# Blocked 32 by 32 products in the triangular inverse of a hybrid RWKV-7 decoder layer

### Which function is being tuned?

```python
def step(state, inp):
    r_t, w_t, k_t, v_t, a_t, b_t = inp
    sa = jnp.einsum('bhvk,bhk->bhv', state, a_t)
    state = (state * w_t[:, :, None, :] + sa[..., None] * b_t[:, :, None, :]
             + v_t[..., None] * k_t[:, :, None, :])
    return state, jnp.einsum('bhvk,bhk->bhv', state, r_t)
...
h = (jax.nn.sigmoid(gate_r) * (y_r @ w_br_rwkv[l])
     + jax.nn.sigmoid(gate_m) * (y_m @ w_br_moba[l]))
x = x + h @ w_out[l]
xn = rms_norm(x, norm_ffn_g[l])
x = x + hier_moe(xn, w_grp[l], b_grp[l], w_exp[l], b_exp[l], w_gate[l], w_up[l], w_down[l])
```

### What does the change do?

At the levels before the last, the products leave out the quarters of a 64 by 64 matrix that lie off the diagonal: each is made of two products of 32 by 32, on four diagonal blocks of TensorE's array, over the two halves j. The last level works on the one off-diagonal block of 32 by 32. The quarters of the four banks that no product writes are zeroed once by VectorE ahead of level 0, and `grow` still adds whole tiles, except at the last level, where it adds only the one block. The masks of levels 1 to 4 and the four key masks move from VectorE to GpSimd.

```diff
@@ -454,6 +454,23 @@
             for w, lo, hi in ((w1, 0, 64), (a1, 64, 128), (g1, 128, 256)):
                 pool.dma_start(WL[:, :, lo:hi], w[0].rearrange("(k p) n -> p k n", p=P)).then_inc(s["lora_w"], 16)
 
+
+            def level_mask(L, b):
+                pool.wait_ge(s["t1"], 2 * L + b - 1)
+                pool.tensor_tensor(NT[:, 4 * b:4 * b + 4], GR[:, 4 * b:4 * b + 4, :, 0, :],
+                                   bcast(bcast(masks[:, L + 1, 0:C], 1, 2), 1, 4), ALU.mult).then_inc(s["nt"], 1)
+
+            def key_mask(ct):
+                v = GR[:, 2 * ct:2 * ct + 2, :, 2:4, :].rearrange("p h e y i -> p (h e) (y i)")
+                pool.tensor_tensor(v, v, bcast(causal, 1, 4), ALU.mult).then_inc(s["gsel"], 1)
+
+            pool.wait_ge(s["gcb"], 4)
+            pool.wait_ge(s["gck"], 4)
+            pool.wait_ge(s["nt"], 2)
+            for L in range(1, LAST + 1):
+                level_mask(L, 0)
+                level_mask(L, 1)
+                key_mask(L - 1)
 
             pool.wait_ge(s["ylo"], 2)
             for j in range(4):
@@ -995,16 +1012,9 @@
                     ins = dve.scalar_tensor_tensor(out=t_, in0=t_, scalar=gain, in1=v, op0=ALU.mult, op1=ALU.mult)
                 ins.then_inc(s["qkn"], 1)
 
-            def level_mask(L, b):
-                if L >= 1:
-                    dve.wait_ge(s["t1"], 2 * L + b - 1)
+            def first_mask(b):
                 dve.tensor_tensor(NT[:, 4 * b:4 * b + 4], GR[:, 4 * b:4 * b + 4, :, 0, :],
-                                  bcast(bcast(masks[:, L + 1, 0:C], 1, 2), 1, 4), ALU.mult).then_inc(s["nt"], 1)
-
-            def key_mask(ct):
-                dve.wait_ge(s["gck"], 2 * (ct // 2) + 2)
-                v = GR[:, 2 * ct:2 * ct + 2, :, 2:4, :].rearrange("p h e y i -> p (h e) (y i)")
-                dve.tensor_tensor(v, v, bcast(causal, 1, 4), ALU.mult).then_inc(s["gsel"], 1)
+                                  bcast(bcast(masks[:, 1, 0:C], 1, 2), 1, 4), ALU.mult).then_inc(s["nt"], 1)
 
             qk_norm(0, qb, gqk[:, 0:1])
             qk_norm(1, kb, VT[:, V_KG:V_KG + 1])
@@ -1022,34 +1032,35 @@
                     dve.tensor_tensor(gram_part(b, q, 0), banks[q][:, :].rearrange("p (c e n) -> p c e n", c=2, e=2),
                                       bcast(bcast(causal, 1, 2), 1, 2), ALU.mult).then_inc(s["gcb"], 1)
                 dve.wait_ge(s["gcb"], 2 * b + 2)
-                level_mask(0, b)
+                first_mask(b)
             for b in range(2):
                 v = XX[:, 4 * b:4 * b + 4].rearrange("p h e x i -> p (h e) x i")[:, :, 1, :]
                 link(dve.tensor_tensor(v, GR[:, 4 * b:4 * b + 4, :, 0, :].rearrange("p h e i -> p (h e) i"),
                                        bcast(masks[:, 0, 0:C], 1, 8), ALU.mult))
                 dve.tensor_tensor(v, v, bcast(id64, 1, 8), ALU.add).then_inc(s["x0"], 1)
+            dve.wait_ge(s["gck"], 4)
+            for i in (1, 2, 4, 5):
+                ins = dve.memset(banks[i][:, :], 0.0)
+            ins.then_inc(s["zb"], 1)
 
             def grow(L, b):
                 n = 2 * L + b
                 dve.wait_ge(s["dx"], n + 1)
-                x = slice(0 if L < LAST else 1, 2)
                 for i in range(2):
-                    v = XX[:, 4 * b + 2 * i:4 * b + 2 * i + 2].rearrange("p h e x i -> p (h e) x i")[:, :, x, :]
-                    d = banks[3 * b + 1 + i][:, :].rearrange("p (n x i) -> p n x i", n=4, x=2)[:, :, x, :]
-                    ins = dve.tensor_tensor(v, v, d, ALU.add)
+                    v = XX[:, 4 * b + 2 * i:4 * b + 2 * i + 2].rearrange("p h e x i -> p (h e) x i")
+                    d = banks[3 * b + 1 + i][:, :].rearrange("p (n x i) -> p n x i", n=4, x=2)
+                    if L < LAST:
+                        ins = dve.tensor_tensor(v, v, d, ALU.add)
+                    else:
+                        for r in (slice(0, 32), slice(C, C + 32)):
+                            ins = dve.tensor_tensor(v[r, :, 1, 32:C], v[r, :, 1, 32:C], d[r, :, 1, 32:C], ALU.add)
                 ins.then_inc(s["xx"], 1)
 
             for L in range(LAST + 1):
                 hmax(L)
-                if L < LAST:
-                    level_mask(L + 1, 0)
-                    level_mask(L + 1, 1)
                 grow(L, 0)
                 hnorm(L)
                 grow(L, 1)
-                if L < 2:
-                    key_mask(2 * L)
-                    key_mask(2 * L + 1)
                 if L in LEVEL_LO:
                     pre_lo(dve, LEVEL_LO[L])
 
@@ -1580,6 +1591,13 @@
                         pe.wait_ge(s["tok"], 2 * i + a + 1)
                     to_tokens(src, a, 6 + a).then_inc(s["tokT"], 1)
 
+            def blocks(L):
+
+                for cp in range(2):
+                    for lo, hi in ((0, 0), (32, 32)) if L < LAST else ((0, 32),):
+                        for j in range(2):
+                            yield cp, j, slice(C * j + lo, C * j + lo + 32), slice(C * j + hi, C * j + hi + 32), lo, hi
+
             for L in range(LAST + 1):
                 for b in range(2):
                     n = 2 * L + b
@@ -1592,10 +1610,10 @@
                         pe.wait_ge(s["gcb"], 4)
                         pe.wait_ge(s["gck"], 4)
                     for u in range(4):
-                        for cp, j, half in halves():
+                        for cp, j, k_, m_, lo, hi in blocks(L):
                             h, o = 4 * b + u, C * (2 * u + cp)
-                            ins = pe.matmul(banks[3 * b][half, o:o + C], NT[half, h, cp, :], XX[half, h, cp, 0, :],
-                                            start=True, stop=True)
+                            ins = pe.matmul(banks[3 * b][m_, o + lo:o + lo + 32], NT[k_, h, cp, hi:hi + 32],
+                                            XX[k_, h, cp, 0, lo:lo + 32], start=True, stop=True)
                     ins.then_inc(s["t1"], 1)
                     if b == 0 and L >= 1:
                         turn(L - 1)
@@ -1603,14 +1621,17 @@
                 for b in range(2):
                     n = 2 * L + b
                     pe.wait_ge(s["t1c"], n + 1)
+                    if n == 0:
+                        pe.wait_ge(s["zb"], 1)
                     for u in range(4):
-                        for cp, j, half in halves():
+                        for cp, j, k_, m_, lo, hi in blocks(L):
                             h = 4 * b + u
                             o, c0 = banks[3 * b + 1 + u // 2], P * (2 * (u % 2) + cp)
                             if L < LAST:
-                                pe.matmul(o[half, c0:c0 + C], XX[half, h, cp, 1, :], T1[half, h, cp, :], start=True, stop=True)
-                            ins = pe.matmul(o[half, c0 + C:c0 + P], T1[half, h, cp, :], XX[half, h, cp, 1, :],
-                                            start=True, stop=True)
+                                pe.matmul(o[m_, c0 + lo:c0 + lo + 32], XX[m_, h, cp, 1, hi:hi + 32], T1[m_, h, cp, lo:lo + 32],
+                                          start=True, stop=True)
+                            ins = pe.matmul(o[k_, c0 + C + hi:c0 + C + hi + 32], T1[m_, h, cp, lo:lo + 32],
+                                            XX[m_, h, cp, 1, hi:hi + 32], start=True, stop=True)
                     ins.then_inc(s["dx"], 1)
                     if b == 0 and L >= 1:
                         values(L - 1)
```

More of the change, by code:

```diff
@@ L98, in build @@
             "consts consts2 w_first gain vecs vecs2 lora_w lora2 biasc xre "
-            "rms0 xsn vecT gmixT gmix xT xnT xhi xlo xmix "
+            "rms0 xsn vecT gmixT gmix zb xT xnT xhi xlo xmix "
             "hi lo_d half projev "
```

### What does the profiler show before the change?

How to read it: one execution, slowest core, us unless ns; L and a number is a source line. 1 busy time by engine, 2 the same in 40 slices (tenths; PEclk the granted TensorE clock), 3 DMA queues, 4 the chain that set the end, 5 groups by cost and what they waited for, 6 DMA issues and landing times.

```text
span 752.1 us, 16052 instructions
## 1 busy us (share of the span) xinstructions
PE 601.6 (80%) x7336; PEld 460.9 (61%) x7336; DVE 263.3 (35%) x492; ACT 179.4 (24%) x304; POOL 35.5 (5%) x61
## 2 busy tenths in 40 slices
PE   3999998999999999998768767776767677557655
PEld 2979987888899998675434444444445444333333
DVE  4977967955366763424101000100010001000101
ACT  5347655333454354210000000000000000000000
POOL 4000000000004000000000000000000000000000
PEclk9999999999999999999978897898889888988898
DMA  9864630300855697799999999999999999999993
GB/s 284 273 195 159 206 113 3 114 3 4 342 218 181 221 375 316 313 429 425 421 427 425 425 421 428 426 423 424 425 427 424 425 426 426 421 425 427 424 420 114
DMA packets 38129, 240.23 MB, mean 319 GB/s; under 512 B 2812, under 2 KB 8156, under 8 KB 21676
## 3 DMA queue, kind: packets, MB, share of 16 engines
q1 hardware_dynamic: 34328, 233.62, 76.5%
q10 hardware_dynamic: 2756, 4.23, 1.8%
q0 software_dynamic: 976, 1.33, 0.7%
HBM read 238.11 MB, written 2.63 MB: 320 GB/s over the span
## 4 chain that ended last, share of the span: by engine, by line
PE 45%; DMA 43%; DVE 7%; issue 3%; SPq 1%; ACT 1%; DVEq 0%
PE bank L1382 22%; DMA ring<-in_w_up_dram 21%; DMA ring<-in_w_gate_dram 10%; PE bank L1860 8%; DMA reg<-in_w_gate_dram 6%; DMA reg<-in_w_up_dram 5%; PE bank L1886 2%; PE bank L1852 2%; DMA ring<-in_w_in_dram 1%; SPq L398 1%; PE bank L1597 1%; PE bank L1895 1%; DVE ring L1039 1%; PE bank L1443 1%; DVE wl L296 1%
## 5 line engine op out<-in xcount | busy, mean ns | idle before, releaser
L1860 PE MATMUL bank<-ring,reg 128*32 128x256 f32 x1248 | 133.9, 495 | 63.8 <-issue 29.6
L1860 PEld LDWEIGHTS bank<-ring,reg 128*32 128x32 f32 x1248 | 71.4, 141 | 101.8 <-issue 91.8
L1382 PE MATMUL bank<-xs,wh 128*128 128x256 f32 x640 | 118.9, 288 | 2.9 <-DVE xs L831 2.9
L1268 DVE TENSOR_TENSOR slab<-bank,reg 64x256 f32<-64x256 f32 x32 | 13.7, 427 | 281.4 <-ACT reg L764 281.3
L1382 PEld LDWEIGHTS bank<-xs,wh 128*128 128x128 f32 x640 | 101.0, 194 | 5.1 <-issue 4.2
L1382 PE MATMUL bank<-xs,wl 128*128 128x256 f32 x320 | 91.0, 284 | 0.0
L1860 PE MATMUL bank<-slab,reg 128*32 128x256 f32 x576 | 62.5, 504 | 31.0 <-DMA slab<-in_w_up_dram 12.1
L764 ACT ACTIVATE reg<-bank 64x256 f32<-64x256 f32 x32 | 12.0, 376 | 293.2 <-PE bank L1860 293.2
L296 DVE TENSOR_TENSOR wl<-ring,wh 128x2048 fp32r<-128x2048 f32 x28 | 63.9, 2290 | 18.8 <-ACT wh L291 18.4
L1860 PEld LDWEIGHTS bank<-slab,reg 128*32 128x32 f32 x576 | 32.6, 143 | 51.2 <-issue 47.3
L1382 PEld LDWEIGHTS bank<-xs,wl 128*128 128x128 f32 x320 | 61.9, 194 | 0.0
(11 more groups left out here) (326 smaller groups left out, 835.9 us busy)
## 6 DMA issues: line engine op xcount, KB each, us to landing
ring<-in_w_up_dram SPq DMA_DIRECT2D x20, 2048.0 KB, 38.8
ring<-in_w_down_dram SPq DMA_DIRECT2D x20, 2048.0 KB, 41.3
ring<-in_w_gate_dram SPq DMA_DIRECT2D x19, 2048.0 KB, 42.4
ring<-in_w_in_dram SPq DMA_DIRECT2D x9, 2048.0 KB, 8.3
slab<-in_w_up_dram SPq DMA_DIRECT2D x9, 2048.0 KB, 38.4
slab<-in_w_down_dram SPq DMA_DIRECT2D x9, 2048.0 KB, 41.8
slab<-in_w_gate_dram SPq DMA_DIRECT2D x9, 2048.0 KB, 41.4
reg<-in_w_gate_dram SPq DMA_DIRECT2D x4, 2048.0 KB, 43.0
```

The costliest lines, as they stand in the source:

```text
L1268: dve.tensor_tensor(hb, gu_bank[b][64:128, 0:256], sg, ALU.mult).then_inc(s["h"], 1)
L1382: ins = pe.matmul(bank_ap, stat[a], mov[b], start=(first and i == 0 and fresh), stop=(last and i == 2), skip_group_check=True)
L1860: ins = pe.matmul(gu_bank[b][32 * j:32 * j + 32, 0:256], xt[k], w[:, k, 256 * (j % 2):256 * (j % 2) + 256], start=(k == 0), stop=(k == KD ...
```

### How long did it take before?

| what | value |
|---|---|
| median of three runs | 755.24 us |
| profiled execution | 753.95 us |
| its span in the trace | 752.1 us |
| TensorE matmul busy | 601.6 us (80%), 7336 records |
| VectorE busy | 263.3 us (35%) |
| GpSimd busy | 35.5 us (5%) |
| first product of the inverse starts | 124.2 us |
| last product of the inverse ends | 164.7 us |
| granted TensorE clock from 124.2 to 190.6 us | 1.00 of full speed |

### What happened to the run time?

New time over old: 1.022, so slower.

The changed kernel takes 771.05 us (769.58 to 773.45, four executions) against 755.96 us for the kernel before on the same chip: a ratio of 1.022, 95% interval 1.0197 to 1.0244. It is slower by 15.1 us, and the forecast was 754.0 us within 749.5 to 758.5. The profiled execution took 773.45 us with a span of 771.6 us.

The account below looks back on a forecast made before the run. The prediction took the inverse's levels, one TensorE chain with VectorE close by, to bound the kernel. About +0.5 us for levels 0 to 3 and -1.7 us for the last summed to -1.2 us: 754.0 us, range 749.5 to 758.5.

Parts of the forecast that it names:

- the levels lie on the path to the end: Inverse, five levels, 124.2 to 164.7 us: one TensorE chain follows up to the experts, so any gain or loss reaches the end.
- VectorE and TensorE stand close together: Inverse: level 2 is VectorE's, 8.89 of 9.00 us busy; level 3 TensorE's, 8.80 us against VectorE's 6.08.
- at most 0.2 us a level from the masks: Early levels of the inverse: masks of 0.6 us leave VectorE, but TensorE close behind limits the gain to 0.2 us each.
- The pace of the small products: Levels 0 to 3: twice the records at perhaps 17 ns each, changing levels by -0.1 to +0.5 us, together about +0.5.
- The strongest way to be slower: Levels 0 to 3: fetching holds records to 25 ns, 3 us more a level, about 765 us; slower by over 0.3%: 0.20.
- The last level: Last level of the inverse: four groups of 32 records go from 1.1 to 0.55 us, less some waiting, about -1.7 us.
- The masks and memsets: Inverse: GpSimd's masks, some 1.2 us each, 3.7 us a level, end inside a level; four memsets fit VectorE's first-score wait.

### Why was the prediction wrong?

**The main cause.** The changed kernel has twice as many TensorE instructions in levels 0 to 3 of the inverse, and TensorE uses them faster than new ones arrive. It issued 128 matmul records of the small blocks in 1.46 us, 11 ns each; with their weight loads those are the 256 instructions of one 16 KB piece of the instruction queue, and such pieces began to arrive only every 3.4 to 4.2 us, once 7.0 us apart. TensorE stood still seven times, for 1.1 to 2.9 us at a time, 13.1 us in all; the inverse grew by 15.1 us (40.4 to 55.5 us) and the kernel with it (755.96 to 771.05 us). The Trainium skill says the same of the pieces, in Runtime: NRT & Kernel Launch, Instruction fetch mechanics: blocks of 16 KiB with 256 instructions, fetched while the engine runs, at a cost that is mostly hidden. The traces agree on the size (14 packets and 0.23 MB in the queue between 124 and 180 us, and 1536 records more for 6 pieces more) and not on the hiding: 13.1 us stood open here.

**What shows it.** Between two stops TensorE executed 256 instructions or exactly two or three times as many, and none of the six stops inside a row of products has a semaphore to wait for. With each small block streaming 64 columns instead of 32 the kernel took 771.93 us, and with 128 columns 771.54 us: up to four times the work of the array is free, because it only fills the gaps. At 128 columns the blocks themselves took 27 ns a record, 3.4 us for 128 matmuls and their loads; that is as long as a piece takes to come, and the gaps had gone but for one of 1.5 us. With levels 0 to 3 put back to whole 64 by 64 products, half the instructions, the kernel took 751.8 us (0.9951 of before, 0.9922 to 0.9979). Twice the instructions are not dear by shortage alone: the 64 by 64 products of the kernel before, cut into two of 32 columns each, never ran short, took 31 ns a record and made the inverse 65.4 us long (779.27 us in its fastest execution, 805 to 810 us in three others).

**What bounds the kernel there.** The forecast held that the levels lie on the path to the end and that VectorE and TensorE stand close together in them. Both are right: what the inverse gained or lost stood in the total (15.1 us more in both in the changed kernel, 2.9 us less in both with small blocks at the last level alone), and the masks moved alone gave 753.32 us, ratio 0.9972 (0.9943 to 1.0), from an inverse 1.6 us shorter. The forecast of at most 0.2 us a level from the masks was too low; the middle levels went from 9.0 to 8.5 us.

**The pace of the small products: the step that failed.** The forecast took 18 ns a record from two short rows of 32 and 62 records, lowered it to 17 ns, and called it the pace of issue for all 384 records of a level. It was wrong both ways. Those rows streamed 64 columns through larger blocks; the new records issue at 11 ns at the full clock. And a long row of them is held by the supply, at 27 ns or more (3.5 us or more for 128). A row of 32 or 62 records cannot show that: in the changed kernel TensorE executed about 180 matmuls and their loads at full pace before it stopped for the first time, 2.9 us after the first. Doubling the instructions should have been priced as pieces: some 405 records and as many loads are 3.2 pieces a level, at 3.5 us about 11 us, against the 9 us of before. Measured were 9.1, 14.4, 11.3 and 13.8 us.

**The other side.** The strongest way to be slower was named rightly, 25 ns a record "because fetching cannot keep up", with 3 us more in each of four levels and 765 us. It was given a chance of 0.20 and lay outside the range. Its cause is the one that was found. Measured was 3.7 us more a level on average (48.6 against 33.8 us for four), and the 1.7 us that the rival still won at the last level were lost too. One of the gaps, 2.9 us at 143.6 us, and one of 1.5 us in the run with 128 columns, came while or just after a weight load of 2 MB held the DMA engines at 400 GB/s; that this load delays the instruction pieces is likely, but no run moved it away.

**The last level.** The forecast took 1.7 us off there, from half the length of its records. That is borne out in kind: the run with small blocks at that level alone had an inverse 1.4 us shorter and took 1.5 us less than the one with moved masks alone; a group of 32 records took 0.62 to 0.69 us, not 0.55. In the changed kernel it was given back: the level took 6.84 us at a mean clock of 0.63, after 6.60 us before.

**The clock.** No step of the forecast spoke of it. It fell to 0.50 inside the second gap and stood there for most of the inverse. By the Trainium skill (TensorE: Matmul & The Clock Gate, What's actually happening) idleness throttles this clock and activity releases it, which fits the order seen here, gap first. It is not the main cost: with 128 columns it was 1.00 through four levels and the time was the same, and with 64 columns a level at full clock took 11.97 us. In that run with 64 columns the pieces also came no closer together than in the changed kernel (3.8 and 3.7 us on average, without the long distance at the weight load). An estimate from the pieces (four levels of 3.2 pieces at 3.5 us, 45 us) leaves about 4 of the 48.6 us to the clock, the delayed piece and the larger distances together. Whether blocks of 32 columns would keep the full clock if instructions were never short stays open: leaving out half of the products lowered it too, but there TensorE waited for VectorE. Behind the inverse, the profiled execution of the changed kernel lost another 4 us that the medians do not show.

**The masks and memsets.** As forecast, GpSimd's masks (mostly 1.25 us each, one of 2.0 us) end inside a level, and the four memsets, 2.11 us, end at 126.5 us, before VectorE takes up the first score at 126.8 us.

### What carries over to other kernels?

Count the instructions of a stage as well as its array work: in this stage TensorE never sustained more than one matmul with its weight load per 27 ns over a long row, with blocks of 32 by 32 and 32, 64 or 128 columns alike. From that it is likely, though no run here tried it, that a split which raises the count pays only while the row stays short or other work paces it. A short row of small products in a trace shows the pace of issue, not that of supply; look at the distance between pieces of the instruction queue in the stage that is to be changed, and count the instructions from one unexplained stop to the next: equal or whole multiples point to the supply. Where a split leaves the count alone, as in the last level here (1.5 us), it pays at once.

### What did the runs show of the hardware?

- Four 32 by 32 float32 blocks side by side issue at 11 ns a record with 32 moving columns, 16 ns with 64 (128 records in 2.00 us) and 26 ns with 128 (124 records in 3.17 us), at the full clock.
- Two 64 by 64 blocks side by side cost 31 ns a record with 32 columns and 30 ns (0.95 us for 32 records) with 64: halving the moving columns saved nothing.
- Instructions that run out show as "issue" in the middle of a row of products, after 256, 512 or 768 instructions since the last such stop, and TensorE goes on 2.2 to 2.6 us after the next piece starts to arrive.
- Beside a weight load of 2 MB at 400 GB/s two pieces began 7.0 us apart instead of 3.4 to 4.2 us; in the kernel before it was 7.4 us, without a stop of TensorE.
- The clock fell to 0.50 in a stage whose matmuls were dense but for gaps of 1 to 3 us, and was 1.00 in the same stage with the same blocks once longer streams filled the gaps.
